# A weight stream laid out in memory by DMA engine instead of by unit

### Which function is being tuned?

```python
D_MODEL = 2048; DEPTH = 2; E_MIX = 4096          # SEQ 128 context, DEC_SEQ 256 latent tokens

def adaln(cond, w_ada, b_ada):                   # w_ada[l]: 2048 x 6144
    return jnp.split(jax.nn.silu(cond) @ w_ada + b_ada, 3, axis=-1)

for l in range(DEPTH):
    h = y * (1.0 + scale) + shift
    if l % 2 == 0:                               # w_in_even: 2048 x 16384, w_out_even: 4096 x 2048
        q, k, v, ga, bg, cg, xin, gb = jnp.split(h @ w_in, 8, axis=-1)
        o_a = attention(q, k, v) * jax.nn.silu(ga)
        o_b = jax.nn.silu(gb) * bg * dwconv(cg * xin, conv_w)
        out = jnp.concatenate([o_a, o_b], axis=-1) @ w_out
    else:                                        # w_in_odd: 2048 x 12288, w_out_odd: 4096 x 2048
        a, b, g = jnp.split(h @ w_in, 3, axis=-1)
        u = dwconv(a * jax.nn.sigmoid(b), conv_w) + conv_b
        u = jax.nn.silu(layernorm(u, ln_g, ln_b))
        out = (u * jax.nn.silu(g)) @ w_out
    y = layernorm(ALPHA * y + gate * out)
```

### What was edited?

The host lays the same units out in another order: by DMA engine (16), then by unit (384, and one that stays empty), then the eight rows that this engine brings of the unit. The rows have no unused bytes between them. A load takes its 128 rows from sixteen places, 385 x 64 KB (25.2 MB) apart, with eight neighbouring rows at each. The load's destination, its size and the order of the loads stay.

```diff
-PITCH = SLOT + P
+ENGINES, ROWS_EACH = 16, 8
 RAW = 11
@@ SyncE
             def load(n):
                 if n >= RAW:
                     used(sp, UNITS[n - RAW])
-                sp.dma_start(raw[n % RAW][:], weights[n, :, 0:SLOT]).then_inc(unit_landed[n % RAW], 16)
+                sp.dma_start(raw[n % RAW][:], weights[:, n]).then_inc(unit_landed[n % RAW], 16)
@@ host
-    weights = np.zeros((len(UNITS), P, PITCH), np.float32)
+    weights = np.zeros((ENGINES, len(UNITS) + 1, ROWS_EACH, SLOT), np.float32)
 
     def put(n, rows_by_block):
 
         k, _, m = rows_by_block.shape
-        weights[n, :, 0:SLOT] = rows_by_block.transpose(1, 0, 2).reshape(P, k * m)
+        weights[:, n] = rows_by_block.transpose(1, 0, 2).reshape(ENGINES, ROWS_EACH, k * m)
@@ host
-            weights[n, :, 0:SLOT] = rows.reshape(P, -1, P)[:, wide_columns(kind, i), :].reshape(P, SLOT)
+            weights[:, n] = rows.reshape(P, -1, P)[:, wide_columns(kind, i), :].reshape(ENGINES, ROWS_EACH, SLOT)
```

### Where does the old version spend its time?

How to read it: one execution, slowest core, us unless ns; L and a number is a source line. 1 busy time by engine, 2 the same in 40 slices (tenths; PEclk the granted TensorE clock), 3 DMA queues, 4 the chain that set the end, 5 groups by cost and what they waited for, 6 DMA issues and landing times.

```text
span 1241.1 us, 14980 instructions; the slowest of 8 cores (1233.9 to 1241.1 us)
## 1 busy us (share of the span) xinstructions
PE 1025.9 (83%) x6568; PEld 409.0 (33%) x6568; DVE 475.1 (38%) x755; ACT 102.0 (8%) x238; POOL 33.3 (3%) x62
## 2 busy tenths in 40 slices
PE   0477798798988889899999999879889987787665
PEld 0355554646522233233333232222222222232221
DVE  5676755454621222243321200040739375411002
ACT  0000010000000101010101000020000101014001
POOL 0000000000000000000000010020101101000000
PEclk9998899899999899898888899989999999999998
DMA  9999999999999999999999999999999999999993
GB/s 306 315 341 342 346 335 317 320 346 326 344 343 342 325 346 336 325 335 309 346 336 340 344 333 344 344 340 339 343 339 340 344 329 347 344 336 345 342 338 150
DMA packets 58820, 411.50 MB, mean 332 GB/s; under 512 B 6554, under 2 KB 7322, under 8 KB 9602
## 3 DMA queue, kind: packets, MB, share of 16 engines
q1 hardware_dynamic: 56434, 404.26, 95.6%
q10 hardware_dynamic: 2320, 6.28, 1.9%
HBM read 409.23 MB, written 1.28 MB: 331 GB/s over the span
## 4 chain that ended last, share of the span: by engine, by line
DMA 66%; PE 31%; DVE 1%; SPq 1%; ACT 0%; issue 0%; ACTq 0%
DMA raw<-weights 66%; PE bank L381 23%; PE bank L474 2%; PE bank L471 2%; PE bank L430 1%; PE bank L399 1%; PE bank L443 0%; PE bank L501 0%; SPq L338 0%; PE bank L523 0%; DVE acc L814 0%; DVE acc_odd L814 0%; PE bank L511 0%; PE bank L524 0%; ACT z L779 0%
## 5 line engine op out<-in xcount | busy, mean ns | idle before, releaser
L381 PE MATMUL bank<-raw,h 128*32 128x512 f32 (+1 forms) x3840 | 474.6, 643 | 47.6 <-DMA raw<-weights 43.5
L381 PEld LDWEIGHTS bank<-raw,h 128*32 128x32 f32 (+1 forms) x3840 | 117.4, 114 | 343.8 <-issue 259.7
L814 DVE SCALAR_TENSOR_TENSOR acc<-raw,cond,acc 128x512 f32<-128x512 f32 x168 | 125.8, 749 | 198.0 <-DMA raw<-weights 197.9
L471 PE MATMUL bank<-h,raw 128*128 128x256 f32 x512 | 124.0, 403 | 27.3 <-DMA raw<-weights 27.3
L474 PE MATMUL bank<-raw,h 128*128 128x512 f32 x256 | 121.3, 626 | 25.7 <-DMA raw<-weights 25.6
L814 DVE SCALAR_TENSOR_TENSOR acc_odd<-raw,cond,acc_odd 128x512 f32<-128x512 f32 x168 | 125.7, 748 | 0.0
L471 PEld LDWEIGHTS bank<-h,raw 128*128 128x128 f32 x512 | 101.8, 202 | 49.0 <-DMA raw<-weights 33.8
L381 PE MATMUL bank<-raw,o 128*32 128x512 f32 (+1 forms) x768 | 87.2, 595 | 6.1 <-DMA raw<-weights 5.7
L430 PE MATMUL bank<-raw,uc 128*64 128x512 f32 x256 | 62.0, 604 | 29.0 <-DMA raw<-weights 28.9
L996 DVE TENSOR_TENSOR products<-u,cw 128x1612 f32<-128x1612 f32 x32 | 58.5, 1829 | 56.7 <-POOL u L1065 56.7
L430 PE MATMUL bank<-raw,h 128*64 128x512 f32 x256 | 61.6, 603 | 21.6 <-DMA raw<-weights 20.7
(11 more groups left out here) (96 smaller groups left out, 395.2 us busy)
## 6 DMA issues: line engine op xcount, KB each, us to landing
raw<-weights SPq DMA_DIRECT2D x384, 1024.0 KB, 30.5
x<-xT ACTq DMA_DIRECT2D x4, 512.0 KB, 10.1
bias<-bias ACTq DMA_DIRECT2D x4, 384.0 KB, 15.1
kcT<-kcache ACTq DMA_DIRECT2D x4, 256.0 KB, 10.8
cv<-vcache ACTq DMA_DIRECT2D x4, 256.0 KB, 18.7
cw<-conf_w ACTq DMA_DIRECT2D x1, 496.0 KB, 9.6
new_k<-k_own SPq DMA_DIRECT2D x1, 416.0 KB, 27.4
new_v<-v_own SPq DMA_DIRECT2D x2, 208.0 KB
```

The lines of the kernel that those rows point to most:

```text
L381: mm = pe.matmul(bank[a][T32 * c:T32 * c + hi - lo, 0:CHUNK], tokens[:, lo:hi], w[:, c, :], start=k == 0, stop=k == last)
L471: mm = pe.matmul(out[:, b * TL:(b + 1) * TL], w[:, t, at:at + P], h[:, kk, :], start=kk == 0 and b == 0, stop=kk == KD - 1 and b == 1)
L814: dve.scalar_tensor_tensor(to[:], w[:, t, :], cond[:, kk:kk + 1], to[:], ALU.mult, ALU.add)\
```

### How fast was the old version?

| | |
|---|---|
| time, median of 3 runs | 1239.93 us (1239.52 to 1240.18) |
| time of the profiled execution | 1242.89 us |
| its span on the slowest core (core 5) | 1241.1 us |
| spans of all cores | 1233.9 to 1241.1 us |
| TensorE / VectorE / ScalarE / GpSimd busy | 83% / 38% / 8% / 3% |
| read from memory by a core | 409.23 MB |

### What was predicted before the run?

The prediction took the weight stream to bound the kernel. Its sum had one term, the rate: 9.5 us less if all stretches reached 340 GB/s, half taken as 5 us, giving 1235 us, range 1214 to 1260.

### Did it help?

Change in run time: +31.6%.

The changed kernel took 1637.86 us (median of five runs, 1628.08 to 1682.12) against 1239.93 us before. The ratio is 1.316, with a 95% interval of 1.3105 to 1.3214: slower by 32%. Runs more than 1.5% above a kernel's fastest are left out of the ratios, here two of the five, and where that leaves one run no ratio is given. The profiled execution's slowest core spans 1636.0 us, 394.9 us more than before.

A forecast was written before the change was run, and what follows sets the result against it.

The forecast's parts named there:

- one term, the rate: Weight stream: rate at which 16 busy engines bring 384 loads of 1 MB, mean 337 GB/s before the change.
- The expected gain of 5 us: Weight stream: unbroken reading lifts all stretches to 340 GB/s, 9.5 us less; half of that taken.
- The rival in the prediction: Weight stream: unpadded streams meet in memory, holding 332 GB/s; 18.5 us more, kernel 1258 us; slower given 0.35.

### Why was the prediction wrong?

The prediction said 1235 us, range 1214 to 1260; the kernel took 1637.86.

**The main cause.** The loads became slow because of the form of their source, not because of how far apart or how aligned the weights lie. 128 rows with one pitch are a two-dimensional source; sixteen stretches of eight rows are a three-dimensional one with an outer size of 16. With that form and the old order of the units (4 KB behind every eighth row of a unit, which keeps the source three-dimensional), the kernel took 1651.51 us, a ratio of 1.335 (1.328 to 1.342). In the changed kernel, too, all 16 DMA engines stay busy, and move 252 GB/s in place of 332.

**What the engines wait for.** The median of the 8 KB packets was 309 ns before. Afterwards it was 545 ns, and 99% took at most 632, about 2 x 309. Eight packets in 309 ns are 212 GB/s, sixteen are 424. Every core of the changed kernel runs at 226 to 237 GB/s from 40 to 240 us, near the rate of eight, and later one reaches 362 in a slice. The reading that fits, which no record shows directly, is that a packet goes by turns with one other: engines collide in pairs while they are in step, that is at the same place of a load at the same time, and are free of each other when they have slipped apart. By this reading cores differ, 1494.6 to 1636.0 us, because they leave step at different times. A run with nothing changed but each load cut in two, partitions 0 to 63 and then 64 to 127, had packets like these (median 574 ns), held 227 to 241 GB/s to the end on its slowest core, and took 1778.16 us (1734.86 to 1810.0). There all engines write one half of the partitions at a time while they are in step. Such a load also reads half as many rows of memory at a time. But leaving out the 512 bytes behind each row moved the time by only 0.3% where all 128 rows had one pitch, and where they lay in eights the loss stayed in every layout: ratios of 1.300 to 1.335 over four of them, and 1577.85 to 1700.52 us in a fifth. So the destination is the likelier place of the collision; that is argued from these runs, not measured.

The Trainium skill's page "SBUF — State Buffer", section "Door 1: The DMA port swizzle", has 16 ports for the DMA engines, gives partitions 0 to 63 eight of them, and puts the rate that eight can reach at about 218 GB/s. The slowest core of the run with each load cut in two held 227 to 241, which is 4 to 11% more, so the figure fits only roughly and the measured rate decides; the fastest core of that run, with loads of both halves under way, reached 353 in a slice. By the page "DMA: Bandwidth & Descriptors" of the Trainium skill, section "The descriptor swizzle", a load of 128 partitions gives engine 0 partitions 0 to 3 and 32 to 35, which all lie behind one port, and likewise each other engine. That isn't eight neighbouring ones, as the prediction took it. If the changed source is dealt out in blocks of eight neighbouring partitions, then by these two pages of the Trainium skill engines 0 and 4 (partitions 0 to 7 and 32 to 39) have the same two ports, and in step only eight of sixteen ports are written at a time. Which engine brings which row is not in the records of these runs, so for the changed kernel this last step is an inference. The runs show packets of up to twice the shortest time, a rate near that of eight engines, and that the form of the source sets both off. A run that kept the sixteen stretches and dealt the partitions as before would settle it; none was made.

**The step that failed.** The prediction argued: "It removes no byte, no load and no wait: the same 8 KB rows go to the same partitions". So its sum had one term, the rate at which the engines bring the loads, and it let that rate move only with memory, to 340 GB/s or, by its rival, to 332. The first half is true: packets, bytes and buffers stayed. The conclusion doesn't follow. The new form of the source was put at nothing, and the rate fell to 252 GB/s, at which 411.5 MB take 1633 us: that is the whole loss. What the form changes, by inference alone, is which engine brings which row, and with it which partitions are written at once. The prediction took it from the diff that each engine had its own eight neighbouring rows already, before the change, and no run shows that.

**The expected gain of 5 us.** It was to come from reading without a break, and no run shows it. In the changed kernel the loss would hide it. With the old order and no bytes between the rows the kernel took 1243.69 us, 0.3% more than with them. What sixteen long streams do with a two-dimensional source was not tried.

**The rival in the prediction.** It had the right side by luck, with the wrong mechanism and size: sixteen streams at multiples of 64 KB were to meet in memory and cost 18.5 us. The change cost 398. Without padding the old order took 1243.69 us, 0.3% more than with it, though its rows stand at multiples of 8 KB. With the padding put back behind each row the sixteen stretches took 1644.67 us, and with 4 KB behind each stretch 1631.98. So alignment in memory isn't the cause: with it broken the ratio was still 1.312 and 1.300, where the changed kernel had 1.316.

**What held.** The stream of weights bounds the kernel, and the other engines follow it: their instructions are unchanged, and transfers went from 66% to 82% of the chain of waits.

### What carries over to other kernels?

When the layout of an operand in memory changes, look at the shape of the transfer that results: a load of 128 rows should keep one pitch for all of them, and a gap after every eighth row is enough to lose a quarter of the rate. Cutting a load into two halves of the partitions loses as much or more. The sign in these runs was DMA engines that are all busy at a lower rate, with 8 KB packets piled up to just twice their shortest time. The fast kernel before looked otherwise: two thirds of its packets were at the shortest time, and a few were much longer.

### What did the runs show of the hardware that was not expected?

- The low rate can last for a whole kernel: with each load cut into two halves of the partitions, one core held 227 to 241 GB/s for about 1700 us, while another core of the same execution reached 353.
- In a slow kernel a single core can go above the best slice of any core before: with 4 KB behind every eighth row, one core reached 361 and 365 GB/s, against 352.
- Neither 512 bytes behind each row nor rows on multiples of 8 KB matter much to the stream in its old order: 1240.18 and 1243.69 us.
